# Twelve instead of eight modulation rows on VectorE, with the convolution moved forward

## What was changed

Rows 16 to 31 are part 3. VectorE added up the odd ones from 17 on, eight; now it adds up 18 to 23 and 26 to 31, twelve, at steps 2, 4, 6, 8, 10 and 11 of bodies 1 and 2. TensorE multiplied rows at steps 0, 3, 6 and 9 of these bodies; now two at step 0 of each (16 and 17, 24 and 25). Convolution operations are shifted from body 3 to the opening, the first fold stands at step 5 in place of 6, and one row of the output product is at step 9.

```diff
-ADA_HEADS = (range(9), (0, 3, 6, 9), (0, 3, 6, 9), (5, 7, 9, 11))
-ADA_HEADS_ADDED = ((), (2, 4, 8, 10), (2, 4, 8, 10), ())
+ADA_HEADS = (range(9), (0,), (0,), (5, 7, 9, 11))
+ADA_HEADS_ROWS = (1, 2, 2, 1)
+ADA_HEADS_ADDED = ((), (2, 4, 6, 8, 10, 11), (2, 4, 6, 8, 10, 11), ())
...
-ADA_OUT = range(0, 10, 2)
+ADA_OUT = (0, 2, 4, 6, 9)
...
-SUMMED = [a for a in range(4 * KT) if KT < a < 2 * KT and a % 2 or a >= 3 * KT - len(ADA_ADDED)]
+SUMMED = [a for a in range(4 * KT) if KT < a < 2 * KT and a % 8 > 1 or a >= 3 * KT - len(ADA_ADDED)]
...
-CONV_OPS = (0, 0, 0, 0, 0, 2) + (3,) * 20 + (2, 1, 1) * 8 + (2,) * 7 + (0,) * 5
...
-CONV_BEGIN = {4: 0, 22: 1}
+CONV_OPS = (0, 0, 0, 0, 1, 1, 4, 4, 4, 3, 4, 3, 4, 4) + (3,) * 12 + (2, 1, 1, 1, 1, 1, 3, 1, 1, 1, 1, 2) * 2 + (2,) * 4 + (0,) * 8
...
+CONV_BEGIN = {4: 0, 20: 1}
...
-                    if body == 3 and n == 6:
+                    if body == 3 and n == 5:
                         dve.wait_ge(taps_added, 2 * ACT_TAPS)
                         fold(cv[:, 0:4, :], cv[:, 4:8, :])
...
                     if n in ADA_HEADS[body]:
-                        ada_row(ada, 3 if body else B_N)
-                        ada += 1
+                        for _ in range(ADA_HEADS_ROWS[body]):
+                            ada_row(ada, 3 if body else B_N)
+                            ada += 1
```

More of the change, by code:

```diff
@@ L59 @@
 CONV_STEPS = 4 * DVE_TAPS + ACT_TAPS
-CONV_OPS = (0, 0, 0, 0, 0, 2) + (3,) * 20 + (2, 1, 1) * 8 + (2,) * 7 + (0,) * 5
-CONV_UNITS = (0, 0, 0, 0, 0, 2, 1, 1, 2, 1, 1, 1, 1, 2, 1, 1, 1, 1, 2, 1, 1, 1, 1, 2, 1, 1, 1, 0, 1, 0, 1,
-              1, 0, 0, 1, 1, 0, 1, 0, 1, 0, 1, 0, 1, 0, 1, 1, 0, 0, 1, 1, 1, 1, 0, 1, 1, 0, 0, 0, 0, 0, 0)
-CONV_BEGIN = {4: 0, 22: 1}
+CONV_OPS = (0, 0, 0, 0, 1, 1, 4, 4, 4, 3, 4, 3, 4, 4) + (3,) * 12 + (2, 1, 1, 1, 1, 1, 3, 1, 1, 1, 1, 2) * 2 + (2,) * 4 + (0,) * 8
+CONV_UNITS = (0, 0, 0, 0, 0, 2, 1, 2, 1, 2, 1, 2, 1, 2, 1, 1, 2, 1, 1, 1, 1, 2, 1, 1, 2, 1, 0, 1, 0, 0, 1,
+              1, 0, 1, 0, 1, 0, 1, 1, 0, 0, 1, 0, 1, 1, 0, 1, 0, 1, 1, 0, 1, 1, 0, 0, 0, 0, 0, 0, 0, 0, 0)
+CONV_BEGIN = {4: 0, 20: 1}
 W_OUT_ORDER = [(j, 0) for j in range(3)] + [(j, q) for j in range(3) for q in (2, 3)] + [(j, 1) for j in range(3)] \
@@ L2173, in _ @@
             for n, (j, q) in enumerate(W_OUT_ORDER):
-                if n in ADA_OUT and n != 8:
+                if n in ADA_OUT:
                     ada_row(ada, 3)
@@ L2179, in _ @@
                 if n == 8:
-                    ada_row(ada, 3)
-                    ada += 1
                     attend1(9, v_ready)
```

## The computation

```python
c_act = jax.nn.silu(c)
mod = c_act @ ada_w[l] + ada_b[l]                 # (1, 2048) @ (2048, 6 * 2048)
sh1, sc1, g1, sh2, sc2, g2 = jnp.split(mod, 6, axis=-1)
h = rms_norm(x, mix_pre_g[l]) * (1.0 + sc1) + sh1
proj = h @ w_in[l]                                # q, k, v, a, g
u = a * jax.nn.sigmoid(g)
u = causal_depthwise_conv(u, conv_w[l], conv_b[l])    # 31 taps, 1024 channels
u = jax.nn.silu(layer_norm(u, conv_ln_g[l], conv_ln_b[l]))
y = jnp.concatenate([moba_attention(q, k, v), u], axis=-1) @ w_out[l]
x = x + g1 * rms_norm(y, mix_post_g[l])
```

## Baseline

| | |
|---|---|
| profiled execution | 2560.97 us, span 2559.0 us |
| TensorE busy, whole span | 2524.8 us, 99% |
| VectorE busy, whole span | 1689.3 us, 66% |
| body 1, 222 to 259 us (37 us) | TensorE 35.94, VectorE 35.63, ScalarE 28.11 us |
| body 2, 259 to 296 us (37 us) | TensorE 37.00, VectorE 34.44, ScalarE 23.54 us |
| body 3, 296 to 333 us (37 us) | TensorE 33.86, VectorE 33.34, ScalarE 23.92 us |
| end of the opening, 145 to 165 us (20 us) | TensorE 20.00, VectorE 19.96, ScalarE 19.23 us |

### One profiled run, no edit

One profiled execution on the slowest core, in us unless ns is written; L12 is line 12 of the kernel. 1 busy time (PEld: TensorE's weight loads), 2 busy tenths in 40 slices (PEclk: granted clock), 3 DMA queues, 4 the chain that ended last, 5 costly groups with the idle time before them and its releaser, 6 DMA issues.

```text
span 2559.0 us, 53522 instructions
## 1 busy us (share of the span) xinstructions
PE 2524.8 (99%) x21292; PEld 2433.1 (95%) x21292; DVE 1689.3 (66%) x2216; ACT 1282.1 (50%) x1825; POOL 61.5 (2%) x120
## 2 busy tenths in 40 slices
PE   6999999999999999999999999999999999999999
PEld 3788989899999999999999999999999999999999
DVE  3488967866666666558656755554766666777667
ACT  2387755644444444447555544444644444444445
POOL 0010000000000000000100000000000000000000
PEclk9999999999999999999999999999999999999999
DMA  9998877466666666564555555555465565555554
GB/s 401 394 371 322 319 267 282 147 224 226 225 227 223 223 228 195 184 193 153 188 163 164 164 180 188 181 182 188 142 196 179 183 197 188 188 186 184 188 182 141
DMA packets 136610, 547.36 MB, mean 214 GB/s; under 512 B 15313, under 2 KB 15569, under 8 KB 124081
## 3 DMA queue, kind: packets, MB, share of 16 engines
q1 hardware_dynamic: 126288, 474.08, 55.0%
q0 software_dynamic: 9760, 68.94, 7.2%
q10 hardware_dynamic: 448, 2.75, 0.3%
HBM read 543.59 MB, written 2.12 MB: 213 GB/s over the span
## 4 chain that ended last, share of the span: by engine, by line
PE 96%; DMA 2%; DVE 1%; ACT 1%; issue 0%; DVEq 0%; SPq 0%; ACTq 0%
PE bank L1940 20%; PE bank L1941 20%; PE bank L1942 20%; PE bank L2131 9%; PE bank L2132 9%; PE bank L2133 9%; DMA ada_pre<-in_ada_first 2%; PE bank L2023 1%; PE bank L2025 1%; PE bank L2024 1%; PE bank L1964 1%; PE bank L1999 1%; PE bank L1986 1%; PE bank L2071 1%; PE bank L2089 1%
## 5 line engine op out<-in xcount | busy, mean ns | idle before, releaser
L1157 DVE TENSOR_TENSOR w_lo<-raw,w_hi 128x1024 fp32r<-128x1024 f32 x836 | 1015.2, 1224 | 657.4 <-ACT w_hi L572 655.6
L572 ACT ACTIVATE w_hi<-raw 128x1024 fp32r<-128x1024 f32 x836 | 875.7, 1058 | 794.5 <-PE bank L1942 446.3
L1940 PE MATMUL bank<-h_hi,w_hi 128*128 128x258 f32 (+1 forms) x2576 | 730.9, 284 | 1.2 <-DVE tg L1543 0.8
L1941 PE MATMUL bank<-h_lo,w_hi 128*128 128x258 f32 (+1 forms) x2576 | 727.0, 282 | 0.0
L1942 PE MATMUL bank<-h_hi,w_lo 128*128 128x258 f32 (+1 forms) x2576 | 726.9, 282 | 0.0
L1940 PEld LDWEIGHTS bank<-h_hi,w_hi 128*128 128x128 f32 x2576 | 485.0, 188 | 4.2 <-issue 3.2
L1941 PEld LDWEIGHTS bank<-h_lo,w_hi 128*128 128x128 f32 x2576 | 485.0, 188 | 0.8 <-issue 0.7
L1942 PEld LDWEIGHTS bank<-h_hi,w_lo 128*128 128x128 f32 x2576 | 485.0, 188 | 0.0
L2131 PE MATMUL bank<-hid_hi,w_hi 128*128 128x256 f32 x1280 | 353.5, 276 | 0.0
L1940 PE MATMUL bank<-h_whole_hi,w_hi 128*128 128x256 f32 x1280 | 353.5, 276 | 0.0
L2132 PE MATMUL bank<-hid_lo,w_hi 128*128 128x256 f32 x1280 | 353.3, 276 | 0.0
(11 more groups left out here) (276 smaller groups left out, 3463.0 us busy)
## 6 DMA issues: line engine op xcount, KB each, us to landing
raw<-in_w_in SPq DMA_DIRECT2D x208, 512.0 KB, 4.2
raw<-in_w_ffn_up SPq DMA_DIRECT2D x176, 512.0 KB, 4.3
ada_raw<-in_ada_w POOLq DMA_DIRECT2D x64, 1024.0 KB, 7.8
raw<-in_w_gate SPq DMA_DIRECT2D x88, 512.0 KB, 4.2
raw<-in_w_up SPq DMA_DIRECT2D x88, 512.0 KB, 4.1
raw<-in_w_down SPq DMA_DIRECT2D x88, 512.0 KB, 4.1
raw<-in_w_ffn_down SPq DMA_DIRECT2D x88, 512.0 KB, 4.5
ada_pre<-in_ada_first SPq DMA_DIRECT2D x32, 1024.0 KB, 9.6
```

The source lines that it names most:

```text
L572: act.activation(w_hi[:, slot], raw[:, slot], ACT.Copy).then_inc(hi_ready, 1)
L1157: dve.tensor_tensor(w_lo[:, slot], raw[:, slot], fp(w_hi[:, slot]), ALU.subtract).then_inc(lo_ready, 1)
L1940: pe.matmul(dst, wh, x_hi(kt), start=first and k == 0, stop=False)
L1941: pe.matmul(dst, wh, x_lo(kt), start=False, stop=False)
```

## Expected

The prediction took TensorE to bound the kernel (99% of the span); -4.8 + 9.5 + 4.5 - 3.8 = +5.4 us, 6.4 with the opening's loss, so about +5 us: 2566.5 us, range 2558 to 2575.

## Measured

The edit hardly moved the run time (+0.49%).

The kernel after took 2573.65 us (median of 6, 2572.2 to 2575.19) against 2561.45 us before: ratio 1.0049, 95% interval 1.0039 to 1.0059, so 12.2 us slower.

What follows compares the result with a forecast made beforehand.

Steps and rivals of the forecast that it cites:

- Row 25: Start of body 2: TensorE wants row 25 near 256 us, its load lands near 266; a stall of about 9.5 us.
- The added rows at body 3: Column sums at body 3: last added row ready about 301.5 us for a use near 297; about 4.5 us of wait.
- The waits for ln_sum: Body 3, with six convolution operations fewer and the fold a step earlier: these waits, 3.8 us, should go.
- the opening: Opening of the kernel, where VectorE had 0.04 us of 20 idle: up to 1 us may be lost.
- The four rows fewer: Four rows leave TensorE at 1.2 us each: 4 x 1.2 = 4.8 us saved.
- its two stalls: TensorE's predicted waits: about 9.5 us for row 25 in body 2, about 4.5 us for the last added row at body 3.

## Review

### Why the prediction had the direction and not the size

**The main cause.** A row is 1 MB of the modulation weights; each is either multiplied by TensorE or added up by VectorE. Four rows of 2.35 us, 9.4 us, went to VectorE, which had 3.4 us of idle time between its first and its last added row, to spare TensorE 4 x 1.2 = 4.8 us. Before the change VectorE's waits in that stretch, 227.7 to 298.4 us, were these alone (us in total, times, longest):

```profile
DVE w_lo L1157 <- ACT w_hi L572: 3.4, 5, 0.9
```

VectorE became the engine that bounds bodies 1 and 2, and TensorE needs its last added row at the start of body 3. On top of that, the order of the rows made one wait in which both engines stand. The kernel took 12.2 us longer. With TensorE's row 25 moved two steps later, which takes that wait away, it was still 6.4 us slower than before (2567.70 us), with VectorE busy 36.69 of 37 us in body 2. With VectorE's third added row moved behind the softmax as well it was 5.4 us slower (2566.48 us), the same within the intervals. So some 6 to 7 us went with the order of the rows and 5.4 us stayed with their number. VectorE's own times say the same: from the start of its first added row to the end of its last it took 70.7 us before, 77.1 us with both of these rows moved, waiting 0.2 us of them, and 86.6 us with the whole change, waiting 9.1 us. The twelve rows without the convolution's move cost 15.8 us, the move without the rows gained 2.7 us.

**Row 25, right in its mechanism, too large in its wait.** The rows pass through a ring of three slots, and the prediction said that VectorE's late row 22 holds the slot of row 25: row 22 done near 258, the load landed near 266, a stall of 9.5 us for TensorE. Measured: done at 258.67, row 25 multiplied from 266.37, a stall of 5.95 us. TensorE came to it at about 260.4 and not at 256, since it had already lost time before (1.7 us for rows_sb, ScalarE's copy of a finished modulation part, 2.2 us for sm, the softmax of the attention, and half clock behind that). With row 25 alone moved two steps later the kernel gained 5.8 us. The wait is worth about its whole length because it closes a circle: TensorE stands for the load, ScalarE for TensorE's free half, VectorE for ScalarE, and VectorE lost 6.98 us there that it needed for its later rows.

**The added rows at body 3, right in mechanism and near in size.** TensorE was to wait 4.5 us there for VectorE's last added row; it waited 3.09 us. With row 25 and the third added row both moved, which shortened TensorE's other waits, this one grew to 6.0 us.

**The waits for ln_sum, right; the opening, not so.** With convolution work moved out of body 3 TensorE's waits for ln_sum, the sums of the layer norm, were to go from 3.8 us; 0.7 us were left, both with the whole change and with the convolution moved alone. Up to 1 us was to be lost in the opening, for want of idle time on VectorE. There nothing was lost: the lag behind the kernel before was 0.35 us at 142 us and 0.34 at 201 us. The convolution's move cost 1.7 us later, in body 0 at 208 us, on ScalarE: its copy rows_sb came at 209.06 us in place of 207.03, behind convolution taps that ran until 207.7.

**The four rows fewer, right as a price, wrong as a gain.** The prediction priced a row on TensorE at 1.2 us. The rows bear that to about 0.1 us: 1.20 us lie between the starts of the products before and behind it, 1.06 us of them the row itself (257.40 us, from which the price was reckoned, stands in no row). But an engine that then waits for VectorE has nothing of it. This is the step that failed: the sum took TensorE's savings and its waits as numbers to be added, where VectorE's work sets the end. The prediction noted that VectorE was nearly as full as TensorE and drew no conclusion from it. The run that moved the third added row behind the softmax, and nothing else, shows it: 3.9 us of waits for sm went, and the waits for the load and the added rows grew by 2.2 and 2.9 us; between the medians 1.4 us were won.

Before the change the window of body 1 had VectorE busy 35.63, TensorE's weight loads 31.67 and its matmuls 35.94 of 37 us. The Trainium skill's page "Perfetto Trace Analysis" (section "Identifying the Most-Contended Engine") advises to judge TensorE by its weight loads or its useful work and not by the matmuls' busy time, since pipelined matmuls mislead. By that reading VectorE, 96% against 86%, was already the fuller engine of body 1; the 0.2 us of waiting that twelve rows left it, with row 25 and the third added row moved, agree.

**Two terms that the prediction did not have.** First, the waits for sm, 4.3 us in all where 1.1 us stood before: the third added row, and three convolution operations behind it, stood at step 6, right ahead of the softmax that TensorE wants at step 8. Second, the clock. Behind four of the waits (two for sm, row 25, the added rows) the granted clock was 0.5, the level of 1.2 GHz; over the three windows of 37 us it was 0.95, 0.91 and 0.91, that is 1.9 + 3.3 + 3.3 = 8.5 us of full speed not granted, about 1.1 us of it while TensorE stood anyway. With the waits filled by spare matmuls the clock was 1.00 in these windows and the kernel took 2569.45 us, 8.4 us more than before in place of 12.2, so 3.8 us were won. So, as an estimate, somewhat under half of the 8.5 us lay on the path, and the rest TensorE would have waited for VectorE. These 3.8 us and the 5.8 us of row 25 overlap, since the slow stretch behind row 25 is in both, and are not to be added.

**Luck in the number.** The forecast was +5 us, and 2573.65 us lies just inside its range, which ended at 2575. With what was measured put in for each of its terms, the prediction's sum would have been -4.8 + 5.95 + 3.1 - 3.1 = +1.1 us: its two stalls were 5 us too long. That stood in for waits (sm, rows_sb, p_t: 5.9 us more than before) and slow clock (about 7.4 us while TensorE worked, an estimate from slices of one microsecond) that it did not have. Together these give 14.4 us, for 13.2 us between the profiled spans.

**What of the remaining 5.4 us is work and what is clock.** In the profiled execution with row 25 and the third added row both moved (4.3 us longer than before) TensorE began the sum of the added rows 5.1 us late. From there to the first sum of ln_sum it was busy 28.51 us at a mean clock of 0.92, for 26.48 us at 1.00 before, so about 2.0 us were lost to the half clock behind the wait for the added rows; 3.1 us came back, the wait for ln_sum that no longer stood there, and the lag was 4.1 us. That VectorE's work alone bounds is read from its timeline: no run kept the twelve rows and took other work from VectorE. Nor did a run part the moved row of the output product from the rows; a wait for p_t at 393 us, 1.26 us for 0.26 before, stands in every run that has both.

### What to carry to other kernels

Before moving work from the busiest engine to the next, compare what is added with the idle time of the receiver in that very stretch (here 9.4 us against 3.4), and not with its share of the whole span (66%). When a ring is shared by two users, follow each slot: whoever frees it late delays a load whose landing (here 7.4 us from issue to use) the other user pays. When one wait is removed and the next grows by about as much, the engine behind both is the bound, and reordering in front of it gains little (1.4 us here).

### What the runs showed of the hardware

Waits of little more than 2 us can cost more than themselves. After 2.16 us for sm, in body 1 of the kernel after, the granted clock was 0.5 for some 3.4 us; it was 0.5 as well after 2.17, 3.09 and 5.95 us later in that kernel. But the 3.14 us for ln_sum in the kernel before, and the 1.75 us for rows_sb after, were followed by no such stretch (1.00 in their slices); nor were two waits for sm at the same place in body 1, 2.23 us with row 25 moved two steps later and 2.97 us with the twelve rows alone. So neither the length of a wait nor its place in the program tells here whether the clock falls. Spare matmuls in the waits kept it: 1.00 in all three windows, where in the kernel after they were 0.95, 0.91 and 0.91.
